# A block's denominator logarithm, product and store one schedule step later in a fused attention and projection loop

**Profile.** One profiled execution on the slowest core, in us unless ns is written; L12 is line 12 of the kernel. 1 busy time (PEld: TensorE's weight loads), 2 busy tenths in 40 slices (PEclk: granted clock), 3 DMA queues, 4 the chain that ended last, 5 costly groups with the idle time before them and its releaser, 6 DMA issues.

```text
span 2149.8 us, 43790 instructions; the slowest of 8 cores (2113.6 to 2149.8 us)
## 1 busy us (share of the span) xinstructions
PE 1896.2 (88%) x15082; PEld 1146.9 (53%) x15296; DVE 1156.6 (54%) x2089; ACT 884.2 (41%) x1341; POOL 423.0 (20%) x745
## 2 busy tenths in 40 slices
PE   6898898698998998872699999999999999999996
PEld 3555465365655555461365565555655555465562
DVE  4454465365655554461465664655647556465552
ACT  3342465365666776681232232332313323233230
POOL 9200402303123040502310212112121020210202
PEclk9999999799999999985799999999999999999998
DMA  9974885855837243427643553535535355353431
GB/s 191 212 221 144 188 198 136 114 182 127 198 93 114 68 65 117 75 48 152 183 158 128 186 181 103 183 129 180 172 118 181 129 177 177 123 177 109 154 140 59
DMA packets 240296, 311.25 MB, mean 145 GB/s; under 512 B 140752, under 2 KB 177744, under 8 KB 238416
## 3 DMA queue, kind: packets, MB, share of 16 engines
q1 hardware_dynamic: 170032, 249.70, 38.3%
q0 software_dynamic: 70048, 58.73, 14.4%
HBM read 261.19 MB, written 83.89 MB: 161 GB/s over the span
## 4 chain that ended last, share of the span: by engine, by line
PE 68%; DVE 9%; issue 9%; ACT 6%; DMA 5%; SPq 2%; POOL 1%; DVEq 0%; ACTq 0%; POOLq 0%
PE ps L719 14%; PE ps L702 10%; PE ps L708 10%; PE ps L485 7%; PE ps L580 5%; PE ps L680 5%; PE ps L637 4%; PE ps L492 3%; PE ps L620 2%; DVE d_tt L1082 2%; DVE d_y L1063 2%; DVE d_aT L1041 2%; ACT c_pt L782 2%; PE ps L604 1%; PE ps L616 1%
## 5 line engine op out<-in xcount | busy, mean ns | idle before, releaser
L708 PE MATMUL ps<-d_x1T,d_wb 128*128 128x512 bf16 x1332 | 326.1, 381 | 31.7 <-DVE d_aT L1041 27.1
L702 PE MATMUL ps<-d_x1T,d_wb 128*128 128x258 bf16 x2816 | 346.4, 274 | 1.3 <-POOL d_x1T L1207 1.3
L860 ACT ACTIVATE d_tt<-ps,s_pp 128x512 f32<-128x512 f32 x176 | 136.8, 777 | 501.4 <-PE ps L702 501.4
L702 PEld LDWEIGHTS ps<-d_x1T,d_wb 128*128 128x128 bf16 x2816 | 275.3, 98 | 73.3 <-issue 1.5
L719 PE MATMUL ps<-d_wfo_b,d_aT 128*128 128x512 bf16 x1379 | 303.5, 379 | 1.5
L1155 POOL TENSOR_TENSOR c_pw<-c_pw,s_m 128x768 bf16<-128x768 bf16 x72 | 119.9, 1680 | 679.2 <-ACT c_pw L782 679.0
L1082 DVE SCALAR_TENSOR_TENSOR d_tt<-ps,s_pp,d_tt 128x512 f32<-128x512 f32 x176 | 131.8, 749 | 194.9 <-ACT d_tt L860 194.9
L719 PEld LDWEIGHTS ps<-d_wfo_b,d_aT 128*128 128x128 bf16 x1408 | 137.8, 98 | 166.2
L708 PEld LDWEIGHTS ps<-d_x1T,d_wb 128*128 128x128 bf16 x1408 | 131.5, 98 | 172.0 <-issue 35.8
L992 DVE TENSOR_TENSOR c_pt<-c_pt,s_m 128x1024 bf16<-128x1024 bf16 (+1 forms) x192 | 128.1, 667 | 140.9 <-ACT c_pt L782 139.7
L580 PE MATMUL ps<-c_qt,c_kt 64*128 64x64 bf16 (+3 forms) x1992 | 172.3, 227 | 26.3 <-ACT c_pt L782 19.2
(11 more groups left out here) (130 smaller groups left out, 2496.7 us busy)
## 6 DMA issues: line engine op xcount, KB each, us to landing
d_wb<-wfis SPq DMA_DIRECT2D x176, 512.0 KB, 4.5
a_xf<-x SPq DMA_DIRECT2D x32, 512.0 KB, 6.1
p_xs<-xTd SPq DMA_DIRECT2D x64, 256.0 KB, 4.3
d_xr<-x SPq DMA_DIRECT2D x32, 512.0 KB, 6.2
x1d<-d_y POOLq DMA_DIRECT2D x32, 512.0 KB, 5.0
d_x1r<-x1d SPq DMA_DIRECT2D x32, 512.0 KB, 4.4
out<-d_y POOLq DMA_DIRECT2D x32, 512.0 KB, 4.1
wfis<-w_fi POOLq DMA_DIRECT2D x44, 256.0 KB, 7.6
```

The lines of the kernel that those rows point to most:

```text
L702: i = e.matmul(bank(2 * (n % 2) + half, 258), lhsT=w[:, dc, 0:128], rhs=x1Ts[:, dc, half * 256: half * 256 + 258], start=(dc == 0), stop=( ...
L708: i = e.matmul(bank(4 + n % 2), lhsT=w[:, dc, 128:256], rhs=x1Ts[:, dc, 1:513], start=(dc == 0), stop=(dc == 7))
L860: e.activation(out=tt_[n % 3][:], in_=AP(ps, (n % 2) * 1024 + 1, [[4096, 128], [512, 2], [1, 256]]), func=AF.Identity, scale=pp[:, 72 + c ...
```

**Starting point.**

| | before |
|---|---|
| median of 3 runs | 2148.01 us (2144.44 to 2149.77) |
| profiled execution, its own time | 2151.65 us |
| its span, slowest core | 2149.8 us (cores 2113.6 to 2149.8) |
| granted TensorE clock, mean of each core | 0.955 to 0.968 |
| busy: PE, DVE, ACT | 1896.2 (88%), 1156.6 (54%), 884.2 us (41%) |
| chain that ended last: PE, DVE, issue, ACT | 68%, 9%, 9%, 6% |

**Reference program.**

```python
def hybrid_mixer(x, positions, w_in, ..., w_out):
    proj = x @ w_in                                   # q, k, v for 12 heads, and 2 x 256 conv channels
    q, k = rope(heads(q)), rope(heads(k))             # first 16 of 64 dims of each head
    for window, dilation in ((128, 1), (512, 4), (2048, 16)):
        o, lse = dilated_band_attention(q, k, v, dilation, window // (2 * dilation))
        ...
    attn = softmax over the three lse, weighted sum of the three o
    u = silu(layer_norm(depthwise_conv(glu(c_val, c_gate), width 31)))
    return concat([attn, u]) @ w_out

x = layer_norm(alpha * x + hybrid_mixer(x))
x = layer_norm(alpha * x + conv_gated_mlp(x))
```

**Patch.** In the schedule, the events that follow a block's last V are placed one loop step later. L, so far placed in the same loop step directly behind V, goes into the list of deferred events with a delay of 1; M's delay goes from 1 to 2 and that of the store from 2 to 3. Deferred events are placed behind the X of their loop step, with the copy and rotation of a projection (qk) ahead of the others. The instructions themselves and the semaphores stay as they are.

```diff
@@ -167,10 +167,9 @@
             s = steps[v]
             if s["kind"] == 4:
                 u = (s["hp"] * 8 + s["w"]) * 2 + s["h2"]
-                say(("L", u))
-                later.append([1, ("M", u)])
+                later.extend([[1, ("L", u)], [2, ("M", u)]])
                 if s["h2"]:
-                    later.append([2, ("ms", u // 2)])
+                    later.append([3, ("ms", u // 2)])
                     nx = s["hp"] + 1
                     if nx < 6:
                         if s["w"] == 1:
```

**Outcome.** Run time went down by 0.91%.

The kernel became faster: the ratio of its times to those of the kernel before is 0.9909, with a 95% interval of 0.9885 to 0.9934. Of its executions one die was slowed in some, whatever the kernel, and the ratio leaves these out; the others took 2124.64, 2128.16 and 2131.06 us, beside 2144.44 to 2149.77 us before. The profiled execution took 2131.06 us.

A forecast was written before the change was run, and what follows sets the result against it. The prediction took TensorE to set the pace, with the change removing no work. A third of its 24.1 us of eviction waits, 8 us, came off 2148 us, other gaps unchanged: 2140 us, range 2122 to 2158.

The forecast's parts named there:

- The bound and the block on ScalarE: TensorE sets the pace; on ScalarE the logarithm heads the queue, waiting 125.8 us in 72 waits for the value product.
- the path to TensorE: Late mask, then late product, delay the next projection's eviction; TensorE pays 24.1 us in 23 waits for it.
- Most of the 125.8 us is off the path: Most of ScalarE's 125.8 us wait before the logarithm is idle time that does not delay the kernel.
- 8 us forecast: A third of TensorE's 24.1 us of projections waiting for evictions is taken as won, 8 us.
- the other gaps: TensorE's remaining gaps, such as loads of weights and convolution, were taken to stay as they are.
- the sum: 2148 us less the 8 us won on projections' waits for evictions gives 2140 us.
- The strongest way to the other side: PSUM bank freed later: a third of 96 blocks wait one more 0.69 us mask, 22 us, 2170 us; slower: chance 0.22.
- The copy to the rotation: ScalarE's projection copy, like the next exponential, would run ahead of the logarithm during the value product; no separate size.

**Why the prediction was right, and which of its terms were off.**

The main cause of the measured gain is the order on ScalarE: the logarithm of a block's denominator no longer stands, waiting for the value product, ahead of the next step's exponential. With the logarithm alone moved one step later, and the product and the store left in place (VectorE's order then is exactly that of before), the kernel took 2110.0 us, a ratio of 0.9811 (0.979 to 0.9832) to the kernel before. The whole change gave 0.9909 (0.9885 to 0.9934), because the later product gives back about half.

- **The bound and the block on ScalarE were right; the path to TensorE was half of it.** The prediction held that TensorE sets the pace, that the logarithm blocks the head of ScalarE's queue, and that TensorE pays for it through late evictions of projections. ScalarE's wait before the logarithm, 125.8 us between 230 and 900 us on the slowest core, has no row any more after the change. The projections' wait for the eviction fell from 23.3 to 7.7 us (mean of 8 cores), and to 11.8 us with the logarithm alone moved. But 8.2 of the 17.0 us that the fused stage gained lie behind its last projection, where no eviction of a projection can be late (355.6 to 347.4 us). The page Perfetto Trace Analysis of the Trainium skill, in the section Tensor Engine Instruction, says that ScalarE and VectorE are strict FIFO, that is, execute strictly in order. The trace agrees: before the change ScalarE stood 2.74 us before one logarithm, until 600.17 us, though the projection that its next copies read had ended at 598.90 us; it then ran the logarithm, its exponential, the projection's copies and two score exponentials without a further wait.
- **"Most of the 125.8 us is off the path" was right.** Moving the logarithm alone took 38.2 us off the fused stage (742.9 to 704.7 us, mean of 8 cores); that is about 30% of 125.8 us, the slowest core's wait.
- **The gain was under-sized: 8 us forecast, about 20 us measured (2147.8 us times 0.0091).** The step was: a third of the projections' wait for the eviction is won, and the other gaps stay as they are. Two thirds of that wait went (15.6 of 23.3 us). The other gaps did not stay: the scores' wait for the exponential, left out of the sum, was 21.5 us before and 4.3 after. A late exponential delays two readers, the mask behind it and the scores that reuse its PSUM banks, and the sum counted only the first.
- **The strongest way to the other side came true, and was outweighed.** It said that the product, with a step less of slack, stands behind one more mask and holds up the value product that needs its PSUM bank, for 22 us. That wait grew from 5.2 to 36.0 us, in 41 waits a core instead of 5, and the mask stood directly ahead of the product for 14.1 us of it, a rotation or convolution instruction for the rest. Two runs show it as the cost of the product's place: with the product and the store alone moved one step later the kernel took 2205.22 us (ratio 1.0245), and with the whole change but the product ahead of that step's mask it took 2102.43 us (ratio 0.9784, 0.9756 to 0.9812), with the wait back at 2.1 us. In the fused stage the sum is 38.2 us won by the logarithm, less 21.2 us given back by the product (704.7 to 725.9 us): 17.0 us. The two do not simply add: with the logarithm in its old place the same move of the product cost 50.6 us (742.9 to 793.5).
- **That the time fell inside the range, 2122 to 2158 us, is in part luck.** The gain by the logarithm and the cost of the product were both larger than the sum had them, and they are opposite. With the product ahead of the mask the kernel took 2102.43 us, below the range; with the product and the store alone moved it took 2205.22 us, above it.
- **The copy to the rotation is at most part of it.** The prediction let the exponential and the projection's copy share the gain. With the logarithm alone moved, 23.5 of the 38.2 us are won in the half of the fused stage in which there is no copy (355.6 to 332.1 us); behind the logarithm stood there exponentials and a few of ScalarE's instructions of the convolution. In the half with projections the shares stay open; the logarithm put between the exponential and the copy gave 0.9883 (0.9866 to 0.99), not to be told from the whole change, but there it hardly waits.
- **Busy time moved too.** The sum took TensorE's work as fixed. The same matmuls took about 5 us less of busy time in the fused stage (646.3 us instead of 651.5).

Almost nothing of the gain lies elsewhere: from the first matmul of the MLP to the end the mean core took 1086.1 us before and 1086.2 after. What stays open is how the 17.2 us by which the scores' wait fell split into time won and time that only moved under the product's wait; in the two runs with the logarithm later and the product not late this wait stood at 14.7 and 14.6 us, about 6.8 us less than before.

**What to carry to other kernels.**

Where an engine executes in order, look for an instruction at the head of its queue that waits for a late producer while the next one is ready and feeds the bottleneck; place it behind that one, even if its own result comes later. Move its consumers by themselves and check what frees a buffer: here the product behind the step's mask, rotation or convolution work cost 21 us more than ahead of the mask. Judge by the sum of the bottleneck's idle time and not by one row, since the gap of a step is booked to the wait that ends last and changes its name when another wait goes.

**What the runs showed of the hardware that was not expected.**

Less idle time on TensorE came with less busy time for the same matmuls. With the logarithm moved alone TensorE was idle 27.4 us less in the fused stage (91.4 to 64.0), and its busy time fell by a further 10.8 us (651.5 to 640.7) for the same matmuls, while the time at the 1.2 GHz level fell from 85.5 to 66.6 us. With the product and the store moved alone all three went the other way: 128.3 us idle, 665.1 busy, 133.2 us at 1.2 GHz. The page TensorE: Matmul & The Clock Gate of the Trainium skill, in its section on what is actually happening, says that the clock is set by how busy TensorE was shortly before; the direction agrees in these runs. How much of the busy time is the clock's is not shown: in the whole change the busy time at the 1.2 GHz level fell by 2.9 us only (62.9 to 60.0, mean of 8 cores), and all busy time by about 5. One place in the trace of the changed kernel shows the order of events, by the value product's six matmuls (start, duration, instruction, idle time before):

```profile
934.71 0.60 PE L603 MATMUL ps<-c_pt,c_v 128*128 128x64 bf16 x6 [0.20 <-DVE c_ms L997]
...
938.88 1.01 PE L603 MATMUL ps<-c_pt,c_v 128*128 128x64 bf16 x6 [1.05 <-DVE c_ms L997]
```

In the nine us before the second line TensorE had stood 1.11, 0.20 and 1.05 us for the product. The granted clock in the records goes from the 2.4 to the 1.2 GHz level at 938.7 us, within the last of these gaps, and the same six matmuls took 1.01 us instead of 0.60.
